# Merge stage of a hybrid decoder layer: the first gate block in the place of the first key pages, the recurrent branch weights in the place of the third and fourth value buffers

**Profile.** How to read it: one execution, slowest core, us unless ns; L and a number is a source line. 1 busy time by engine, 2 the same in 40 slices (tenths; PEclk the granted TensorE clock), 3 DMA queues, 4 the chain that set the end, 5 groups by cost and what they waited for, 6 DMA issues and landing times.

```text
span 1966.3 us, 33052 instructions
## 1 busy us (share of the span) xinstructions
PE 1786.0 (91%) x12221; PEld 1199.8 (61%) x12221; DVE 608.3 (31%) x1287; ACT 408.9 (21%) x958; POOL 329.7 (17%) x545
## 2 busy tenths in 40 slices
PE   4999988799888999996999999989999999999966
PEld 3777632588754655554777746666666666666632
DVE  1331026434424464442000035911111111111147
ACT  2010025122114333433000002111111111111121
POOL 4000000335201003331000000012222222222210
PEclk9999988799957999997999999999999999999988
DMA  9212137000105159998220042159999999999976
GB/s 289 83 43 97 44 110 262 30 3 3 23 4 191 61 152 318 326 330 287 80 72 14 20 152 70 65 225 396 382 382 392 366 390 389 382 390 379 381 252 240
DMA packets 127043, 396.96 MB, mean 202 GB/s; under 512 B 31320, under 2 KB 33370, under 8 KB 105302
## 3 DMA queue, kind: packets, MB, share of 16 engines
q1 hardware_dynamic: 101654, 333.00, 45.2%
q0 software_dynamic: 25280, 62.46, 9.1%
HBM read 381.64 MB, written 36.54 MB: 213 GB/s over the span
## 4 chain that ended last, share of the span: by engine, by line
PE 69%; DMA 12%; DVE 8%; issue 5%; ACT 3%; SPq 3%; POOL 0%; ACTq 0%; DVEq 0%; POOLq 0%
PE psum L2532 12%; PE psum L2386 10%; PE psum L1920 9%; DMA arena<-in_w_exp_up 9%; PE psum L2537 3%; PE psum L2562 3%; SPq L398 3%; PE psum L2275 2%; PE psum L2397 2%; PE psum L2329 2%; PE psum L2568 2%; PE psum L2291 1%; PE psum L2293 1%; PE psum L1862 1%; PE psum L2240 1%
## 5 line engine op out<-in xcount | busy, mean ns | idle before, releaser
L2532 PE MATMUL psum<-arena 128*128 128x256 f32 x1024 | 231.6, 383 | 7.9 <-DMA arena<-in_w_exp_up 6.8
L2532 PEld LDWEIGHTS psum<-arena 128*128 128x128 f32 x1024 | 192.6, 190 | 58.8 <-issue 30.4
L2386 PE MATMUL psum<-arena 128*128 128x288 f32 x768 | 191.5, 412 | 15.1 <-DMA arena<-in_w_in 11.0
L1920 PE MATMUL psum<-arena 128*128 128x292 f32 (+1 forms) x736 | 184.5, 412 | 2.0 <-DVE arena L1261 2.0
L2386 PEld LDWEIGHTS psum<-arena 128*128 128x128 f32 x768 | 147.9, 193 | 58.5 <-issue 15.7
L1920 PEld LDWEIGHTS psum<-arena 128*128 128x128 f32 (+1 forms) x736 | 137.4, 187 | 49.0 <-issue 7.6
L686 POOL TENSOR_TENSOR arena<-arena 64x256 f32<-64x256 f32 x102 | 75.1, 737 | 428.0 <-DVE arena L1371 388.9
L1770 DVE TENSOR_TENSOR arena<-arena,psum 128x256 f32<-128x256 f32 x64 | 22.8, 356 | 333.4 <-ACT arena L1127 333.4
L2537 PE MATMUL psum<-arena 128*64 128x256 f32 x1024 | 117.8, 379 | 1.8 <-ACT arena L1120 0.8
L2562 PE MATMUL psum<-arena 128*128 128x512 f32 x256 | 115.2, 592 | 0.0
L2537 PEld LDWEIGHTS psum<-arena 128*64 128x64 f32 x1024 | 84.0, 134 | 45.6 <-issue 23.8
(11 more groups left out here) (489 smaller groups left out, 2582.8 us busy)
## 6 DMA issues: line engine op xcount, KB each, us to landing
arena<-in_w_exp_gate SPq DMA_DIRECT2D x64, 1024.0 KB, 7.6
arena<-in_w_exp_up SPq DMA_DIRECT2D x64, 1024.0 KB, 11.5
arena<-in_w_exp_down SPq DMA_DIRECT2D x64, 1024.0 KB, 12.1
arena<-in_cache_v POOLq DMA_DIRECT2D x128, 256.0 KB, 5.5
arena<-in_cache_k SPq DMA_DIRECT2D x128, 256.0 KB, 5.3
arena<-in_w_ada SPq DMA_DIRECT2D x12, 2048.0 KB, 10.1
arena<-in_w_in SPq DMA_DIRECT2D x10, 2048.0 KB, 8.1
arena<-ykD SPq DMA_DIRECT2D x3, 3072.0 KB, 17.2
```

The lines of the kernel that those rows point to most:

```text
L1920: ins = pe.matmul(psum[0:M, banks[k], 0:NCOL // 2], w[:, c, :], hT[:, c, NCOL // 2 * k:NCOL // 2 * (k + 1)], start=(c == 0), stop=(c == DC ...
L2386: ins = pe.matmul(psum[:, b0 + half, 0:NT // 2], w[:, a, col], src[:, a, NT // 2 * half:NT // 2 * (half + 1)], start=(a == 0), stop=(a == ...
L2532: ins = pe.matmul(psum[:, 2, EFF * k:EFF * k + EFF], hgT[0][:, c, :], wgu[0][:, k, c, :], start=(c == 0), stop=(c == DC - 1))
```

**Old kernel.**

- time, median of 3 runs: 1965.17 us (1960.81 to 1967.58)
- the profiled execution's own time: 1968.18 us
- its span: 1966.3 us, mean granted TensorE clock 0.941
- TensorE matmul busy: 1786.0 us (91%)
- the other engines busy: VectorE 31%, ScalarE 21%, GpSimd 17%
- the chain that ended last: PE 69%, DMA 12%, DVE 8%, issue 5%, ACT 3%, SPq 3%
- merge matmuls (L2386), 768 recorded: 191.5 us busy, idle before 15.1 us, of it 11.0 us ended by the DMA of `in_w_in`

**Computes.**

```python
P = h @ p['w_in']                                   # h: (rows, 1024)
...                                                 # y_r: recurrent branch, y_f: attention branch, (rows, 512) each
merged = (jax.nn.sigmoid(P[..., OFF_GR:OFF_GF]) * (y_r.astype(x.dtype) @ p['w_br_r'])
          + jax.nn.sigmoid(P[..., OFF_GF:IN_COLS]) * (y_f @ p['w_br_f']))
x = x + g1[:, None] * (merged @ p['w_out'])
...
h2 = modulate(x, p['norm2_g'], sh2, sc2)
x = x + g2[:, None] * lax.map(lambda t: moe_ffn(t, p), h2)
```

**Patch.** Four of the places in which merge weights are kept are different, and with them the waits ahead of their loads:

- gate blocks 20 and 23 go to `gate_place`, which is the space of key page buffers 0 and 1 (counted by landing semaphore 3), and not to ring slot 2; block 22 goes to ring slot 2 and not to slot 1.
- `w_brr` goes to ring slot 1 (value buffers 2 and 3) and not to the key pages' space.
- The load of block 20 stands ahead of that of `w_brr`. Block 20 is issued after the last key transpose (`kt_tr`), where `w_brr` was; `w_brr` after `vq_mm` 29. Block 21 still waits for `vq_mm` 32.
- Block 23 takes the place of block 20 and waits for the latter's last use at `mg_ps` 13; it waited for `mg_ps` 15. Block 24 waits for the last use of block 21 at `mg_ps` 15; it waited for 16.
- Block 25 now reuses the place of `w_brr`, and so has a wait for `mg_ps` 32 ahead of it.

```diff
@@ -138,6 +138,7 @@
         wdown = view(ring0 + 6144, 2, D)
         wplace = wring + [view(CONST, DC, 512)]
         ada_bias = vtok[64:72, NTP, :]
+        gate_place = view(CONST + DC * NCOL, DC, 512)
@@ -203,7 +204,7 @@
         mergedT = view(small0, DC, NT)
-        w_brr = view(PM0, NPAIR, D)
+        w_brr = view(ring0 + 4096, NPAIR, D)
@@ -281,8 +282,11 @@
-        slot_of = [0, 1, 2, 0] + [1, 2, 0, 1, 2, 0, 1, 2] + [0, 1, 3, 0, 1, 3, 0, 1] + [n % 3 for n in range(20, 27)] + [1]
+        slot_of = [0, 1, 2, 0] + [1, 2, 0, 1, 2, 0, 1, 2] + [0, 1, 3, 0, 1, 3, 0, 1] + [3, 0, 2, 3, 0, 1, 2] + [1]
         landed_at = [16 * sum(2 if m == 26 else 1 for m in range(n + 1) if m != 3 and slot_of[m] == slot_of[n]) for n in range(28)]
+
+        def place_of(n):
+            return gate_place if n in (20, 23) else wplace[slot_of[n]]
@@ -295,7 +299,7 @@
             if n < 24:
-                return mg_ps, 16 * ((n - 20) // 2) + 15 + (n - 20) % 2
+                return mg_ps, 16 * ((n - 20) // 2) + 13 + 2 * (n % 2)
@@ -410,7 +414,7 @@
                 kind, j = blocks[n]
-                slot, landed = (wplace[slot_of[n]], w_landed[slot_of[n]]) if n != 3 else (ada_slot, g_landed)
+                slot, landed = (place_of(n), w_landed[slot_of[n]]) if n != 3 else (ada_slot, g_landed)
@@ -521,9 +525,9 @@
                 pages(q)
 
             sp.wait_ge(kt_tr, 16 * NB)
+            weights(20)
+            sp.wait_ge(vq_mm, 4 * NB - 3)
             load(w_brr, t['w_br_r'].rearrange("(c p) n -> p c n", p=128), br_landed)
-            sp.wait_ge(vq_mm, 4 * NB - 2)
-            weights(20)
             sp.wait_ge(vq_mm, 4 * NB)
             weights(21)
             sp.wait_ge(ot_ps, NB)
@@ -545,6 +549,7 @@
                          modD[b + 1:b + 2, j * D:j * D + D].broadcast_to([8, D]), bc_landed)
+            sp.wait_ge(mg_ps, 4 * DC)
             weights(25)
             weights(26)
@@ -1850,7 +1855,7 @@
                 pe.wait_ge(w_landed[slot_of[n]], landed_at[n])
-                return wplace[slot_of[n]] if n < 27 else wdown
+                return place_of(n) if n < 27 else wdown
```

**Estimate beforehand.** TensorE was taken as the merge's limit except at two waits for gate weights; 4.1 + 3.4 = 7.5 us takes the kernel from 1965.2 to 1957.7 us, range 1953.0 to 1962.5 us.

**After the run.** The edit saved 0.54% of the run time.

| | before | after |
|---|---|---|
| median, 18 runs each | 1964.03 us | 1953.66 us |
| ratio of the runs, 95% interval | | 0.9946 (0.9933 to 0.9959) |
| profiled execution, its span | 1966.3 us | 1949.9 us |
| mean granted TensorE clock of it | 0.941 | 0.947 |
| merge matmuls, busy | 191.5 us | 189.1 us |

What follows compares the result with a forecast made beforehand.

Steps and rivals of the forecast that it cites:

- Second wait: TensorE's wait ahead of m = 4 in the merge: block 23, released at `mg_ps` 13, lands near 1017; whole 4.1 us goes.
- First wait: TensorE's wait ahead of the merge's first product: block 21 lands at 925.5 behind a shorter queue, 3.4 us less.
- The sum: Whole kernel: 4.1 + 3.4 = 7.5 us gained, from 1965.2 to 1957.7 us.
- The other side: Counter-case at merge head and experts: queues share, block 21 lands at 928 or later, gains are given back; 1967 us.
- late value page: Ahead of the merge, near 911: a value page arriving late costs 2 us, part of the case for 1967 us.
- time given back by the experts: In the expert stage: its loads give back the rest of the gain, part of the case for 1967 us.

**Why the prediction was right, and short by a clock term.**

The main cause of the 10.6 us is what was forecast: two waits of TensorE for gate weights, one gone (4.12 us to 0) and one shorter (12.02 us to 9.19). With only the wait ahead of m = 4 removed the kernel ran 4.9 us faster, with only the wait ahead of the first product shortened 3.3. To it comes a term that the forecast left out, TensorE's clock behind the wait that is gone. From the traces: 4.12 us of wait ahead of m = 4, 1.69 us of low clock behind it, and 2.83 us of the wait ahead of the first product, together 8.6 us. It is 1.1 us above the 7.5 of the forecast, and within the measured 8.1 to 13.2, where 7.5 is not: the 1.69 us that the forecast left out, less the 0.6 us by which it had the first wait too short.

- **Second wait: right, 4.1 us.** The forecast released gate block 23, which m = 4 needs, at the end of its place's last use and not two products later. Block 23 was said to land near 1017, before m = 4 starts near 1025. In the changed kernel it is issued at 998.94 and lands 8.2 us later, when the matmuls of m = 3 still run, and the wait is 0. With this release alone put into the old kernel it ran 4.9 us faster (2.4 to 7.7).
- **First wait: right in kind, 0.6 us too large.** The forecast had block 21, the last load that the merge's first product waits for, land at 925.5 from an issue near 916.9, so 3.4 us less than before. Measured was an issue at 909.36 and 9.2 us to landing, and a wait of 9.19 us where there were 12.02: 2.83 us less. The mechanism was as said: it is issued as late as ever, at the last value product, with a shorter queue ahead. `w_brr`, 5.5 us ahead of it, took 8.2 us, so it still had 2.7 us to go. In the changed kernel with block 23 released as late as before the wait was 8.63 us, and that kernel ran 3.3 us faster than before (0.8 to 5.7). The wait is 3.4 us shorter there, as forecast, so the forecast's term lies within what two executions show. The Trainium skill says that on each DMA engine descriptors of a row are consumed in ring order but a later one may finish first (DMA: Bandwidth & Descriptors, section Queues, rings and completion order). The traces agree with the first half as far as whole loads show it: block 21 landed 5.6 us behind block 20 before, and 6.5 us behind `w_brr` after, each in the order of issue. That a later one finishes first no run here shows. After, with part of `w_brr` ahead and `w_brf` issued 1.2 us behind it, block 21 needed 9.2 us, where block 23 with nothing else queued needed 8.2; how much of that is `w_brr` and how much `w_brf` was not tried.
- **What failed: the merge matmuls were counted at one speed.** The sum took only waits, and carried the 96.24 and 95.29 us of the two halves over as if they were the work itself. At the granted clock of 1.00 a half takes 93.6 us, as the old kernel showed with TensorE kept busy in both waits. So 95.29 holds 1.69 us of low clock that the second wait causes. It could be read from the trace of before: 0.58 in the 3.7 us behind the wait. The window from 1025 to 1030 us hides it and reads 0.99, because in this short wait the clock still reads 1.00 while TensorE stands idle. The Trainium skill has the clock depend on how busy TensorE has been recently (TensorE: Matmul & The Clock Gate, section What's actually happening). The traces agree: 0.50, the 1.2 GHz level, behind the first wait, 0.58, so that level for most of 3.7 us, behind the second, and 1.00, the 2.4 GHz level, behind both when they are filled with products at the same DMA rate.
- **No such term at the head.** The first wait became shorter but not short: 9.19 us idle still lowers the clock, and the merge's first products run at 0.50. The matmuls of the first half took 96.43 us behind a wait of 8.63 us, and 96.24 behind 12.02. The whole merge took 2.0 us over its 187.2 at full clock after the change (a wait of 9.19 us ahead of it), and 2.4 us in the old kernel with only the second wait removed (11.84 us). The first halves alone give 2.65 us in the old kernel (12.02 us) and 2.83 in the changed one with block 23 late (8.63 us). The cost is not in the order of the waits' lengths, so the 0.7 us by which the changed kernel is better than the one before is not given to the change; one execution of each can't rule it out.
- **The other side didn't come.** Loads that share the queues so much that block 21 lands at 928 or later, a late value page, and time given back by the experts would have made 1967 us. Block 21 landed 9.2 us after its issue, where 928 stood for 11 us or more. No late value page shows: from the load after the last key transpose to the end of the page stage it takes 16.1 us before and 15.8 after. From the first transpose of `h2` to the first expert product it takes 118.96 us before and 118.83 after. From there to the end it takes 670.6 us before and 672.2 after, so the profiled execution did give back 1.7 us of its gain; the three experiments took 670.7 to 671.2 us, 670.7 in the one with the changed places, so this is not shown to be the change's.

What stays open: between the 8.6 us of the traces and the 10.6 of the runs there are 2 us, less than the half width of the interval. Whether anything is behind them isn't known. The 7.4 us by which the profiled execution of the changed kernel was ahead when the page stage ended are not shown to be the change's: kernels with the old places ended that stage at 913.8, 916.8 and 921.6 us, those with the changed ones at 909.4 and 917.2, in one execution each.

**What to carry to other kernels.**

When a wait of TensorE is removed, count the wait and then look at the granted clock in the first microseconds behind it, in a window that begins where the matmuls begin again; here the removed wait gave back both, and the one that was only shortened gave back none that can be told from the spread of single executions. A load that is released by a counter should be released by the count of its place's last reader: here the place was free some 12 us before the load's counter was reached. And where a load can't be issued earlier, what is queued ahead of it can: with the 2 MB load ahead of it issued 5.5 us and not 2.8 us before it, the wait for the gate block was 2.8 us shorter. One thing stays untried: TensorE waits for block 21 ahead of the first product, though only the third product of a chunk reads it. In the changed kernel block 20 is in place at 905.3 and `w_brr` at 912.1, both ahead of the 918.6 at which TensorE may begin, so a wait placed ahead of the third product could take away more of the 9.19 us.

**What the runs showed of the hardware.**

A wait of 4.1 us costs more than 4.1 us: the clock behind it reads 0.58 for 3.7 us, and the work takes 1.7 us longer. In the wait itself it reads 1.00, so a window that averages both hides it. A wait of 8.6 to 12 us already reads 0.50 to 0.53 in its second half (0.50 from 915.0 to 918.6 in the changed kernel) and costs 2.0 to 2.8 us behind it, against 1.7 us behind the short one. Keeping TensorE busy with 33 products that nobody reads, in waits that stay as long as they were, made the kernel 5.5 us faster (2.2 to 8.6), of which the traces of the merge show 4.3.
